# A paged attention stage that runs the compressed branch of the next pair of sequences at the end of a round

### Which function is being tuned?

```python
def compress_rows(k, pe, w1, b1, w2):
    halves = k.reshape(bsz, tk // L_STRIDE, L_STRIDE, N_KV_HEADS, HEAD_DIM)
    lead = jnp.einsum('bnlgd,lde->bnge', halves, w1r[0])
    trail = jnp.einsum('bnlgd,lde->bnge', halves, w1r[1])
    hidden = jax.nn.gelu(lead[:, :-1] + trail[:, 1:] + pe_term + b1)
    return hidden @ w2

def nsa_attend(q, q_pos, kc, vc, c_end, ks, vs, kw, vw, kw_pos, gate):
    s_c = jnp.einsum('bqghd,bcgd->bghqc', q, kc).astype(jnp.float32) * scale
    p_c = masked_softmax(s_c, c_end[None, :] <= q_pos[:, None])
    o_c = jnp.einsum('bghqc,bcgd->bqghd', p_c.astype(vc.dtype), vc)
    imp = jnp.sum(p_c, axis=2)
    ...
    imp_sel = imp_half.reshape(bsz, N_KV_HEADS, tq, n_sb, L_SEL // L_STRIDE).sum(-1)
    ...
    score = jnp.where(future, -1.0, jnp.where(forced, FORCE_SCORE, imp_sel))
    _, idx = lax.top_k(score, min(N_SEL, n_sb))
    ...
    s_s = jnp.einsum('bqghd,bgqkld->bghqkl', q, k_sel).astype(jnp.float32) * scale
    ...
    s_w = jnp.einsum('bqghd,bkgd->bghqk', q, kw).astype(jnp.float32) * scale
    ...
    return gate[..., 0:1] * o_c + gate[..., 1:2] * o_s + gate[..., 2:3] * o_w
```

### What does the change do?

The compressed scores, softmax, importance, value product and block choice of round `p + 1` are done at the end of round `p`; those of round 0 stand ahead of the loop. The four quarters of the compression of `p + 1` come in one stretch at the start of round `p`. ScalarE copies the trailing halves of the compression behind the first turned group. In rounds 2 and 3 the first eight compression pages are issued by SyncE and the other eight by GpSimd, with a semaphore of their own. Every computation is kept.

```diff
@@ -1216,9 +1216,15 @@
                 v = eng.value_load(c.pages[0:1, at:at + 1], min_val=0, max_val=POOL - 1)
                 eng.dma_start(dst[:, a], c.d["cache"][bass.ds(v, 1)].rearrange("o p s e -> (o p) s e")[:, parts]).then_inc(arrived, 16)
 
+        cmp_rest_in = [sem(f"cmp_rest_in{i}") for i in range(2)]
+
         def cmp_arrived(p):
 
-            return (c.first_pages_in, 256) if p == 0 else (cmp_in[p % 2], 256 * ((p + 1) // 2))
+            if p == 0:
+                return [(c.first_pages_in, 256)]
+            if p == 1:
+                return [(cmp_in[1], 256)]
+            return [(cmp_in[p % 2], 128 + 256 * (p % 2)), (cmp_rest_in[p % 2], 128)]
 
         FIRST, SECOND = range(PAGES), range(PAGES, 2 * PAGES)
         KT = [(1, a, P) for a in range(4)] + [(1, 4, 64)] + [(0, a, P) for a in range(PAGES)] + [(0, PAGES, 64)]
@@ -1242,7 +1248,7 @@
             window(1)
             for p in range(2, NP):
                 sp.wait_ge(cmp_ps, p - 1)
-                pages(sp, p, cmp_pg[p % 2], slice(0, 2), cmp_in[p % 2])
+                pages(sp, p, cmp_pg[p % 2], slice(0, 2), cmp_in[p % 2], FIRST)
                 sp.wait_ge(pv_ps, 3 * (p - 1))
                 pages(sp, p, kv_pg[p % 2], slice(2, 4), first_rest_in[p % 2], FIRST)
                 window(p)
@@ -1253,6 +1259,8 @@
             for p in range(2):
                 pages(pool, p, kv_pg[p], slice(2, 4), second_rest_in[p], SECOND)
             for p in range(2, NP):
+                pool.wait_ge(cmp_ps, p - 1)
+                pages(pool, p, cmp_pg[p % 2], slice(0, 2), cmp_rest_in[p % 2], SECOND)
                 pool.wait_ge(pv_ps, 3 * (p - 1))
                 pages(pool, p, kv_pg[p % 2], slice(2, 4), second_rest_in[p % 2], SECOND)
 
@@ -1261,7 +1269,8 @@
             def compress(p, quarter):
 
                 if quarter == 0:
-                    pe.wait_ge(*cmp_arrived(p))
+                    for arrived in cmp_arrived(p):
+                        pe.wait_ge(*arrived)
                     if p >= 2:
                         pe.wait_ge(ot_out, 4 * (p - 1))
                 s, g = quarter // 2, quarter % 2
@@ -1317,25 +1326,18 @@
                                start=True, stop=True)
             mm.then_inc(small_ps, 1)
             compressed_keys(0)
-            pe.wait_ge(small_out, 3)
-            pe.wait_ge(qb_zero, 9)
-            for p in range(NP):
-                b = p % 2
-                more = p + 1 < NP
+            def compressed_scores(p):
                 pe.wait_ge(kc_out, 2 * p + 2)
                 for e in range(2):
                     mm = pe.matmul(c.ps[rows[e], 6, P:P + 63], query(p, e), kc[:, e * 64:e * 64 + 63], start=True, stop=True)
                 mm.then_inc(sc_ps, 1)
-                if p == 0:
-                    wide_selected(0)
-                    wide_window(0)
-                if more:
-                    compress(p + 1, 0)
+
+            def importance(p):
                 pe.wait_ge(pc_ready, p + 1)
                 pe.matmul(c.ps[:, 7, 256:319], c.k("same"), pc[:, 0:63], start=True, stop=True).then_inc(imp_ps, 1)
                 pe.transpose(c.ps[0:63, 6, 0:P], pc[:, 0:63], c.k("ident")).then_inc(pct_ps, 1)
-                if more:
-                    compress(p + 1, 1)
+
+            def compressed_values(p):
                 pe.wait_ge(pct_out, p + 1)
                 pe.wait_ge(imp_out, p + 1)
                 for e in range(2):
@@ -1344,9 +1346,20 @@
                         mm = pe.matmul(c.ps[lo:lo + 32, 4, P:P + HD], pt[0:63, lo:lo + 32], vc[0:63, e, g * HD:(g + 1) * HD],
                                        start=True, stop=True, tile_position=(0, lo))
                 mm.then_inc(pv_ps, 1)
+
+            pe.wait_ge(small_out, 3)
+            pe.wait_ge(qb_zero, 9)
+            compressed_scores(0)
+            wide_selected(0)
+            importance(0)
+            wide_window(0)
+            compressed_values(0)
+            for p in range(NP):
+                b = p % 2
+                more = p + 1 < NP
                 if more:
-                    compress(p + 1, 2)
-                    compress(p + 1, 3)
+                    for quarter in range(4):
+                        compress(p + 1, quarter)
                 for w, groups in TURN:
                     pe.wait_ge(exp_w, 2 * p + 1 + w)
                     for n in groups:
@@ -1376,13 +1389,16 @@
                     mm.then_inc(pv_ps, 1)
                 if more:
                     compressed_keys(p + 1)
+                    compressed_scores(p + 1)
                     wide_selected(p + 1)
                 pe.wait_ge(o_ready, p + 1)
                 if p:
                     pe.wait_ge(ot_out, 4 * p)
                 pe.transpose(c.ps[:, 5, 0:P], o[:], c.k("ident")).then_inc(ot_ps, 1)
                 if more:
+                    importance(p + 1)
                     wide_window(p + 1)
+                    compressed_values(p + 1)
 
         @block.scalar
         def _(act):
@@ -1413,18 +1429,23 @@
                 for h in range(HG):
                     act.activation(qb[r, :, g, h], qs[r, h].rearrange("p (b t) -> p b t", b=NB), ACT.Copy).then_inc(qb_zero, 1)
             hidden_tanh(0)
-            for p in range(NP):
-                more = p + 1 < NP
+
+            def compressed(p):
                 act.wait_ge(kc_ps, p + 1)
                 act.activation(kc[:], c.ps[:, 6, 0:P], ACT.Copy).then_inc(kc_out, 1)
                 act.activation(vc[:], c.ps[0:63, 7, 0:2 * P].rearrange("p (e n) -> p e n", e=2), ACT.Copy).then_inc(kc_out, 1)
                 act.wait_ge(bias_c, p + 1)
                 act.activation(pc[:, 0:63], c.ps[:, 6, P:P + 63], ACT.Exp, bias=s1[:, 1:2], scale=SCALE,
                                accum_out=s1[:, 2:3]).then_inc(exp_c, 1)
+
+            def compressed_turned(p):
                 act.wait_ge(pct_ps, p + 1)
                 act.activation(pt[0:63, 0:P], c.ps[0:63, 6, 0:P], ACT.Copy).then_inc(pct_out, 1)
-                if more:
-                    trails(p + 1)
+
+            compressed(0)
+            compressed_turned(0)
+            for p in range(NP):
+                more = p + 1 < NP
 
                 def wide_exp(w):
                     act.wait_ge(bias_w, 2 * p + 1 + w)
@@ -1443,20 +1464,26 @@
                     ins.then_inc(pt_out, 1)
 
                 wide_exp(0)
-                for n in range(3):
-                    turned(n)
+                turned(0)
+                if more:
+                    trails(p + 1)
+                turned(1)
+                turned(2)
                 wide_exp(1)
                 act.wait_ge(pv_ps, 3 * p + 1)
                 turned(3)
                 turned(4)
                 if more:
                     hidden_tanh(p + 1)
+                    compressed(p + 1)
                 act.wait_ge(ot_ps, p + 1)
                 for h2 in range(2):
                     src = c.ps[HD * h2:HD * (h2 + 1), 5, 0:P].rearrange("p (b g n t) -> p b g n t", b=2, g=2, n=4)[:, :, h2]
                     dst = c.aT[HD * h2:HD * (h2 + 1), :, SEQ + 16 * p:SEQ + 16 * (p + 1)].rearrange("p n (b t) -> p b n t", b=2)
                     for e in range(2):
                         act.activation(dst[:, e], src[:, e], ACT.Copy).then_inc(ot_out, 1)
+                if more:
+                    compressed_turned(p + 1)
 
         @block.vector
         def _(dve):
@@ -1489,8 +1516,8 @@
             hidden(0)
             hidden_out(0)
             dve.wait_ge(small_out, 3)
-            for p in range(NP):
-                more = p + 1 < NP
+
+            def chosen_blocks(p):
                 g3 = gs[:, p].rearrange("p (h r) -> p r h", r=3)
                 link(dve.tensor_tensor(gb[:], g3, c.k("headpick").unsqueeze(1).broadcast_to([P, 3, 8]), ALU.mult))
                 link(dve.tensor_reduce(gsel[:], gb[:], AX, ALU.add))
@@ -1518,6 +1545,9 @@
                 link(dve.tensor_reduce(s1[:, 13:14], b17[:, 2], AX, ALU.max))
                 link(dve.tensor_scalar(b17[:, 3], b17[:, 2], s1[:, 13:14], NEG, ALU.is_equal, ALU.mult))
 
+            chosen_blocks(0)
+            for p in range(NP):
+                more = p + 1 < NP
                 nm = c.k("newmask")[:, 64 * p:64 * (p + 1)]
                 dve.wait_ge(wide_ps, p + 1)
                 for a in range(2):
@@ -1552,6 +1582,8 @@
                 link(dve.scalar_tensor_tensor(o[:, 0:HD], c.ps[:, 2, P:P + HD], s1[:, 9:10], o[:, 0:HD], ALU.mult, ALU.add))
                 link(dve.scalar_tensor_tensor(o[:, 0:HD], c.ps[:, 4, 0:HD], s1[:, 10:11], o[:, 0:HD], ALU.mult, ALU.add))
                 dve.tensor_copy(o[:, HD:2 * HD], o[:, 0:HD]).then_inc(o_ready, 1)
+                if more:
+                    chosen_blocks(p + 1)
 
 
 def merge(nc, c):
```

### What does the profiler show before the change?

How to read it: one execution, slowest core, us unless ns; L and a number is a source line. 1 busy time by engine, 2 the same in 40 slices (tenths; PEclk the granted TensorE clock), 3 DMA queues, 4 the chain that set the end, 5 groups by cost and what they waited for, 6 DMA issues and landing times.

```text
span 1259.0 us, 17384 instructions
## 1 busy us (share of the span) xinstructions
PE 1048.6 (83%) x6707; PEld 666.5 (53%) x6707; DVE 413.0 (33%) x928; ACT 328.0 (26%) x666; POOL 251.5 (20%) x551
## 2 busy tenths in 40 slices
PE   5999999788987776989999689998787888788770
PEld 5999999656665553767744433333333333233320
DVE  4346536646844443432412441100000000000006
ACT  6433221445642222221010212222222112221222
POOL 0005960388832110000000011111101011111110
PEclk9999999878978876989999779998989989999995
DMA  9322334331018541970050669999999999999966
GB/s 345 136 68 69 108 120 165 104 145 39 2 34 259 180 138 45 363 276 1 14 237 33 258 244 397 393 407 408 403 402 396 407 397 405 402 400 405 413 277 230
DMA packets 74992, 299.66 MB, mean 238 GB/s; under 512 B 12470, under 2 KB 34870, under 8 KB 48406
## 3 DMA queue, kind: packets, MB, share of 16 engines
q1 hardware_dynamic: 65854, 279.91, 57.8%
q0 software_dynamic: 7904, 17.59, 4.3%
q10 hardware_dynamic: 1152, 1.05, 0.3%
HBM read 284.27 MB, written 25.05 MB: 246 GB/s over the span
## 4 chain that ended last, share of the span: by engine, by line
DMA 27%; PE 25%; DVE 3%; issue 2%; SPq 2%; ACT 1%; POOL 0%; POOLq 0%; DVEq 0%
DMA local_tail<-in_w_exp 14%; DMA arena<-in_w_exp 12%; PE ps L2215 6%; PE ps L1788 5%; PE ps L1748 3%; PE ps L1709 3%; PE ps L1758 2%; PE ps L2232 2%; DVE arena L2374 1%; SPq L2124 1%; SPq L2129 1%; PE ps L2202 1%; PE ps L1725 1%; PE ps L1720 1%; PE ps L1778 1%
## 5 line engine op out<-in xcount | busy, mean ns | idle before, releaser
L2215 PE MATMUL ps<-arena,local_tail 128*64 128x512 f32 x760 | 197.5, 609 | 29.1 <-DMA arena<-in_w_exp 22.0
L353 PE MATMUL ps<-local_project 128*128 128x288 f32 (+4 forms) x1608 | 207.1, 291 | 14.8 <-DVE local_project L491 11.4
L353 PEld LDWEIGHTS ps<-local_project 128*128 128x128 f32 (+1 forms) x1608 | 205.5, 185 | 16.0 <-DVE local_project L392 11.3
L2317 DVE SCALAR_TENSOR_TENSOR local_tail<-arena,ps 64x512 f32<-64x512 f32 x32 | 21.7, 679 | 423.0 <-ACT arena L2283 422.9
L2215 PEld LDWEIGHTS ps<-arena,local_tail 128*64 128x64 f32 x760 | 63.5, 139 | 135.5 <-issue 133.9
L2232 PE MATMUL ps<-arena 128*64 128x512 f32 x256 | 93.0, 698 | 30.9 <-DMA local_tail<-in_w_exp 14.1
L2160 POOL DMA_INDIRECT scratch_rows<-local_tail,arena x32 | 29.5, 922 | 388.5 <-ACT local_tail L2291 387.4
L2232 PE MATMUL ps<-local_tail,arena 128*64 128x512 f32 x256 | 91.5, 684 | 13.1 <-DMA local_tail<-in_w_exp 13.1
L2215 PE MATMUL ps<-local_tail 128*64 128x512 f32 x264 | 80.0, 595 | 4.1 <-DMA local_tail<-in_w_exp 3.0
L2291 ACT ACTIVATE local_tail<-ps 64x512 f32<-64x512 f32 x64 | 37.9, 593 | 146.1 <-PE ps L2232 145.3
L2232 PEld LDWEIGHTS ps<-arena 128*64 128x64 f32 x256 | 27.3, 157 | 77.8 <-issue 74.4
(11 more groups left out here) (407 smaller groups left out, 1513.4 us busy)
## 6 DMA issues: line engine op xcount, KB each, us to landing
arena<-in_w_exp SPq DMA_DIRECT2D x127, 1024.0 KB, 29.2
local_tail<-in_w_exp SPq DMA_DIRECT2D x65, 1024.0 KB, 29.4
arena<-in_w_rest SPq DMA_DIRECT2D x9, 1024.0 KB, 5.7
local_attention<-in_cache SPq DMA_DIRECT2D x56, 128.0 KB, 2.4
arena<-in_w_wide SPq DMA_DIRECT2D x6, 1040.0 KB, 4.9
arena<-scratch_sig SPq DMA_DIRECT2D x2, 2304.0 KB, 13.4
arena<-in_x SPq DMA_DIRECT2D x2, 2048.0 KB, 11.5
arena<-in_cache SPq DMA_DIRECT2D x32, 128.0 KB, 2.4
```

Source lines behind the costliest of these rows:

```text
L353: mm = pe.matmul(out, stationary(s, k), moving(m, k), start=k == 0 and a == 0, stop=k == KD - 1 and a == 2)
L2215: mm = pe.matmul(c.ps[SLOTS * u:SLOTS * (u + 1), BANKS[q][u], :], XT[:, 4 * half + k], c.sets[s][2 * half + u][:, k], start=half == 0 and ...
```

### How fast was the old version?

| | before |
|---|---|
| measured time, median of three | 1251.62 us (1248.97 to 1253.91) |
| span of the profiled execution | 1259.0 us |
| first compressed scores of round 1, 2, 3 | at 419.93, 448.77, 477.53 us |
| last matmul of sample attention | at 496.82 us |
| first matmul of the tail | at 498.86 us |
| sixteen compression matmuls that start at 455.72 us | 1.95 us |

### Did it help?

Change in run time: -1.3%.

The kernel after the change takes 1237.88 us (median of four, 1236.06 to 1238.65) against 1252.76 us before. The ratio is 0.987, with a 95% interval of 0.985 to 0.989. In a later set of runs, on a chip where the kernel before took 1255.29 us, it took 1237.42 us, ratio 0.985 (0.982 to 0.989). The table of times before has 1251.62 us from three executions; with a fourth the median is 1252.76 us.

The account below looks back on a forecast made before the run. The prediction took TensorE's chain of matmuls, with holes, to bound the rounds where the change acts. Its terms, 5.95 + 5.8 + 2.5 + 1.5 - 4.1, gave 11.7 us gained: 1240 us, range 1234 to 1246.5 us.

Parts of the forecast that it names:

- The page waits go: Compression in rounds 1 and 2: its waits of 2.90 and 3.05 us for pages close, as GpSimd issues half; 5.95 us gained.
- The selected exponential is ready in rounds 0 to 2: TensorE's 1.93 us waits in rounds 0 to 2 close, with blocks chosen ahead of some 8 us of compression; 5.8 us gained.
- The last round gains 2.5 us: Last round: importance no longer waits 1.50 us for the softmax or stands behind 1.03 us of window matmuls; 2.5 us gained.
- The new costs: Ends of three rounds: scores wait 0.72 us for copied keys, ScalarE's 0.65 us of trailing copies delay TensorE; 4.1 us lost.
- "About 1.5 us" of clock: Sixteen matmuls behind each page wait, 2.65 and 3.50 us against 1.95 us later on, speed up without holes; about 1.5 us.
- TensorE sets the pace, the rounds are one chain of its matmuls: Where the change acts: TensorE's matmul chain bounds the rounds, with holes waiting for pages and small VectorE and ScalarE steps.

### Why was the prediction right, and which steps were off?

The forecast was 1240 us in 1234 to 1246.5 us, a gain of 11.7 us; measured were 1237.88 us, 14.9 us less than before. The main cause is that TensorE waits less in the sample stage, 25.7 us in place of 35.7 us; to this comes that its matmuls run at a higher clock behind the holes that closed, so that the same work takes 81.4 us in place of 85.4 us. These 10.0 and 4.0 us are the whole 14.0 us that the stage lost, from 121.1 to 107.1 us; the tail moved forward, with its own length the same within 1.6 us. (These compare with the second of two profiles of the kernel before. In the first, of 1259.0 us, the stage took 126.6 us with 36.4 us idle and 90.2 us busy.) The forecast of the waits, 10.15 us when the terms other than the clock are added up, was right to within 0.2 us; the clock was too small by 2.5 us, which is the miss in the stage.

- **The page waits go (5.95 us forecast): right.** They were 2.90 and 3.05 us, in the second profile 0.53 and 4.04 us, and are none after; a third of 1.1 us in round 0 went too, so that it is 5.7 us against the second profile. With the page issues divided and nothing else, the kernel took 1246.03 us against 1253.82 us beside it.
- **The selected exponential is ready in rounds 0 to 2 (5.8 us): right.** All three waits of 1.93 us are gone.
- **The last round gains 2.5 us: the waits did, the time hardly.** The waits ahead of the last transposes fell from 8.25 us (1.50, 0.36, 6.39) to 5.30 us, by 2.95 us. But from the compressed keys to those transposes passed 13.7 us both in the second profile before (465.41 to 479.11) and after (452.44 to 466.16), of which 0.63 us after is a wait that the forecast counts among its costs. The importance came no sooner after the keys, 6.0 us instead of 6.1 us, since the wide scores ahead of it took 3.63 us at the lower clock after and 1.94 us before.
- **The new costs (4.1 us): right.** Scores waiting for the keys cost three times 0.63 us, and the trailing copies between the turned groups three times 0.79 us (1.15 less 0.36), 4.3 us together.
- **"About 1.5 us" of clock: mis-sized, this is the term behind the miss in the stage.** It counted only the matmuls behind the two page waits. The step that failed is that it left out the transposes and value matmuls behind the exponential's holes: 72 value matmuls took 2.30 us in three of four rounds before, and 1.35 us after in rounds 0 to 2. The term is 4.0 us against the second profile and 8.8 us against the first. It is a net figure: transposes and value matmuls took 5.1 us less in all and compression 2.1 us less, but the wide scores of the selected pages took 2.0 us more (14.5 in place of 12.5 us), and the remaining ones about 1 us more. So the new order also moved a part of the low clock to the ends of its rounds; why it falls there was not tried. That the gain can come from the holes alone is shown: in the kernel with the page issues divided, useless matmuls put into the exponential's holes brought the time from 0.992 to 0.984 of the kernel before (1246.03 and 1236.48 us), with the data arriving no sooner. That is as fast as the whole change, which took 1237.42 us on the same chip. The Trainium skill, "TensorE: Matmul & The Clock Gate", section "Loop structure matters more than you think", says that the loop nest decides whether matmuls stay at the high clock. This trace agrees: with compression, transposes and value matmuls in one stretch, 14.6 us of each of the first three rounds ran at 1.00 after, where the stretches behind the exponential's holes, up to the end of the value matmuls, ran at 0.55, 0.79 and 1.00 before.
- **"TensorE sets the pace, the rounds are one chain of its matmuls": wrong for rounds 1 and 2.** There the chain of SyncE's page issues, some 1.06 us each and never waiting for TensorE, set when compression could start. With the new order but all sixteen compression pages on SyncE the kernel took 1251.03 us, 2.8 us less than before: what the order won became 8.2 us of page waits. The last compression started 79.1 us into the stage, as in the kernel before (77.9 and 79.9 us), and at 68.6 us with both parts. So the division was what let the order pay. In profiled stage time it took 6.0 us from the second profile (121.1 to 115.1), and the order on top of it 8.0 us (115.1 to 107.1).

The Trainium skill, "DMA: Bandwidth & Descriptors", section "Issuing engines are not separate DMA queues", says that issuing from several engines saves only sequencer time, usually small beside the transfer. The first half agrees: the DMA share times the length of the stage is 61.8 us before (0.51 of 121.1) and 61.0 us after (0.57 of 107.1), so the transfers themselves kept the DMA engines busy as long. The second half is not the case here: an issue with its register load took 1.06 us of SyncE against 2.9 us from issue to landing (the median of its compression pages before), and it was this time that bounded rounds 1 and 2.

Left open: the medians of the kernel with divided issues, without and with filling, differ by 9.5 us and come from two chips; their profiled spans differ by 8.2 us and their stages by 5.9 us. The rest lies ahead of and behind the stage, where nothing was changed. Open is also why the same hole of 1.93 us was followed by the full clock in one of its three rounds, in both profiles before and with the page issues divided: the value matmuls behind it took 1.35 us there.

### What carries over to other kernels?

When a hole ends with the arrival of a transfer, look whether the issuing queue ever waits: here it did not, so that queue was the chain, and reordering the compute alone mostly moved the wait. Price a hole ahead of small matmuls with what follows it as well, reading the granted clock of the next stretch; here the gain computed from waits alone was 4 us too small. And take a second profile of the kernel before when its profiled span lies off the median, since here one stage differed by 5.5 us between two of them.

### What did the runs show of the hardware?

- A hole of 1.93 us, followed by transposes with waits of 0.25 and 0.36 us between them, had TensorE's granted clock fall from 1.00 to a mean of 0.59, between its two levels of 2.4 and 1.2 GHz. Filling 1.75 us of 2.11 us kept it at 0.98. The fall did not come each time: with the same hole in round 2 of the same kernel the next 6.6 us were granted 1.00.
- The lower clock was put off and not always avoided: in the filled kernel the stretch with the wide scores that came next ran at 0.50, the level of 1.2 GHz, in round 0 and at full speed in rounds 1 and 2 (3.68 us, and twice 1.94 us, for the same eight matmuls).
- GpSimd needs 1.16 us for one issue with its register load (0.55 busy, 0.61 between), SyncE 1.06 us, while both issue.
- The kernel before spreads from 1248.01 to 1262.37 us over 24 runs, the one with divided page issues from 1245.88 to 1247.99 us over five. That the page chain and the clock together make that spread is a guess, and was not tried.
